# Regrouping the projection tiles that fill the beats of a first attention: one tile ahead of the first scores, one tile a pair later

### What is the reference?

```python
h = _rmsnorm(x, norm_mix[layer])
p = h @ ev_w_in[j]
qa, ka, va = [p[..., i * A_WIDTH:(i + 1) * A_WIDTH].reshape(B, S, A_HEADS, HEAD_DIM) for i in range(3)]
o0 = 3 * A_WIDTH
o1 = o0 + B_Q_RANK        # 768: six tiles of 128, cq0 to cq5
o2 = o1 + B_KV_RANK       # 256: two tiles of 128, ckv0 and ckv1
a_out = _dilated_mixture(qa, ka, va, t5_bias)
b_out = _mla(p[..., o0:o1], p[..., o1:o2], p[..., o2:o2 + B_ROPE], ev_q_gain[j], ev_kv_gain[j],
             ev_w_uq[j], ev_w_ukv[j], cos, sin)
x = x + jnp.concatenate([a_out, b_out], -1) @ ev_w_out[j]

def _mla(c_q, c_kv, k_pe, q_gain, kv_gain, w_uq, w_ukv, cos, sin):
    q = (_rmsnorm(c_q, q_gain) @ w_uq).reshape(B, S, B_HEADS, B_NOPE + B_ROPE)
    kv = (_rmsnorm(c_kv, kv_gain) @ w_ukv).reshape(B, S, B_HEADS, B_NOPE + B_V)
    ...
```

### What does the change do?

The first compressed-key tile `ckv0` leaves the filling of the first pair (40 products become 32) and is computed with the eight half tiles ahead of the first scores. The sixth compressed-query tile `cq5` leaves the filling of the third pair (64 become 56) and opens that of the fourth (16 become 24). The norm of the compressed queries follows in the fourth pair: the sums of its last two tiles go from beats 0 and 1 to beats 1 and 3, its roots from beat 2 to beat 4, its factors and outputs from beats 2 and 3 to beats 4 and 5, and the addition of the roped keys from beat 1 to beat 3. The number of instructions is the same.

```diff
--- before.py
+++ after.py
@@ -1316,10 +1316,10 @@
                 m = e.activation((v_in if kind == "vin" else u)[:, n, :], bank, ACT.Gelu_apprx_tanh)
             copied(p, name, m)
 
-        fill = [Filler([("ckv0", 8), ("ckv1", 8), ("rope", 8), ("v0", 8), ("v1", 8)]),
+        fill = [Filler([("ckv1", 8), ("rope", 8), ("v0", 8), ("v1", 8)]),
                 Filler([("v2", 8), ("v3", 8), ("q2", 8), ("k2", 8)]),
-                Filler([("q3", 8), ("k3", 8)] + [(f"cq{t}", 8) for t in range(QT)]),
-                Filler([(f"key{n}", 2) for n in range(4)] + [(f"value{t}", 2) for t in range(TT)])]
+                Filler([("q3", 8), ("k3", 8)] + [(f"cq{t}", 8) for t in range(QT - 1)]),
+                Filler([(f"cq{QT - 1}", 8)] + [(f"key{n}", 2) for n in range(4)] + [(f"value{t}", 2) for t in range(TT)])]
         queries = Filler([(0, QT), (1, QT)], 6)
         fill2 = [Filler([("v0", 8), ("v1", 8)]), Filler([("v2", 8), ("v3", 8), ("q2", 8), ("k2", 8)]), Filler([("q3", 8), ("k3", 8)])]
         partial = {3: Filler([((0, 0, 4), 4), ((1, 0, 4), 4)]),
@@ -1496,7 +1496,7 @@
                 for i in range(2):
                     m = pe.matmul(k.bank[0:HEADS, 2 + i, :], t5_sb, hot[:, i * 512:(i + 1) * 512], start=True, stop=True)
                 m.then_inc(t5_bias.sem, 1)
-                for name in proj.names[0:8]:
+                for name in proj.names[0:9]:
                     unit(pe, proj, slot, name)
                 for p in range(PAIRS + 1):
                     for b in range(BEATS):
@@ -1512,8 +1512,8 @@
                             norm_kv.sum(pe, 1)
                         if p == 3 and b == 0:
                             norm_q.sum_folded(pe, 0)
-                        if p == 3 and b < 2:
-                            norm_q.sum(pe, 4 + b)
+                        if p == 3 and b in (1, 3):
+                            norm_q.sum(pe, 4 + b // 2)
                 for p in range(PAIRS + 1):
                     for b in range(BEATS):
                         latent.tensor_beat(pe, p, b)
@@ -1592,7 +1592,7 @@
                         if p == 1 and b == 1:
                             norm_kv.root(e, 0)
                             norm_kv.root(e, 1)
-                        if p == 3 and b == 2:
+                        if p == 3 and b == 4:
                             norm_q.root(e, 0)
                             norm_q.root(e, 1)
                         first.scalar_beat(e, p, b)
@@ -1710,16 +1710,16 @@
                             norm_kv.factor(v, b - 2)
                             for t in range(KVT):
                                 norm_kv.out(v, b - 2, t)
-                        if p == 3 and b == 1:
+                        if p == 3 and b == 3:
                             proj.await_done(v, "cq5")
                             after(v, roped_keys, 0)
                             after(v, *proj.copied_at("rope"))
                             v.tensor_tensor(k_heads[64:96, 0, :], rot[64:96, 0, :], rot[64:96, 1, :], ALU.add).then_inc(roped_keys.sem, 1)
-                        if p == 3 and 2 <= b < 4:
-                            norm_q.factor(v, b - 2)
-                        if p == 3 and 2 <= b < 4:
+                        if p == 3 and 4 <= b < 6:
+                            norm_q.factor(v, b - 4)
+                        if p == 3 and 4 <= b < 6:
                             for t in range(QT):
-                                norm_q.out(v, b - 2, t)
+                                norm_q.out(v, b - 4, t)
                 for p in range(PAIRS + 1):
                     for b in range(BEATS):
                         latent.vector_beat(v, p, b)
```

### What does the profiler show before the change?

One profiled execution on the slowest core, in us unless ns is written; L12 is line 12 of the kernel. 1 busy time (PEld: TensorE's weight loads), 2 busy tenths in 40 slices (PEclk: granted clock), 3 DMA queues, 4 the chain that ended last, 5 costly groups with the idle time before them and its releaser, 6 DMA issues. The chain is left out here.

```text
span 2868.0 us, 35950 instructions
## 1 busy us (share of the span) xinstructions
PE 2716.9 (95%) x15102; PEld 1783.4 (62%) x15102; DVE 1132.7 (39%) x2206; ACT 522.7 (18%) x1160; POOL 535.4 (19%) x371
## 2 busy tenths in 40 slices
PE   7998999999999999999999999789969999996998
PEld 4443467777886446888887745788833337872333
DVE  2315633444412233444433265655232135643223
ACT  1324421000001232101001221444011011011011
POOL 1000002333341010244442300011000004431000
PEclk9999999999999999999999999999989999998999
DMA  8110115776222221222122301100279981228994
GB/s 261 72 68 34 44 58 218 270 264 214 82 94 86 88 85 45 78 85 88 66 81 118 111 16 60 39 17 10 117 306 421 421 352 69 84 99 350 421 421 202
DMA packets 70041, 431.11 MB, mean 150 GB/s; under 512 B 8202, under 2 KB 9017, under 8 KB 25720
## 3 DMA queue, kind: packets, MB, share of 16 engines
q1 hardware_dynamic: 65080, 412.48, 37.7%
q0 software_dynamic: 4800, 16.33, 1.6%
HBM read 422.33 MB, written 13.79 MB: 152 GB/s over the span
## 5 line engine op out<-in xcount | busy, mean ns | idle before, releaser
L461 PE MATMUL bank<-h,weight_ring 128*128 128x256 f32 x912 | 218.8, 383 | 1.1 <-DVE arena L385 1.0
L461 PEld LDWEIGHTS bank<-h,weight_ring 128*128 128x128 f32 x912 | 170.5, 190 | 36.9 <-issue 13.3
L1281 PE MATMUL bank<-h,weight_ring 128*128 128x512 f32 (+2 forms) x464 | 183.1, 547 | 5.4 <-DVE h L267 3.4
L3351 PE MATMUL bank<-h,weight_slots 128*128 128x256 f32 (+1 forms) x576 | 174.2, 459 | 0.0
L616 PE MATMUL bank<-arena,weight_ring 128*128 128x256 f32 x704 | 155.0, 379 | 0.0
L3351 PEld LDWEIGHTS bank<-h,weight_slots 128*128 128x128 f32 x576 | 109.7, 193 | 62.6 <-issue 46.8
L2835 PE MATMUL bank<-weight_slots,tokens_T 128*64 128x512 f32 x592 | 146.2, 613 | 1.3 <-issue 1.3
L1281 PEld LDWEIGHTS bank<-h,weight_ring 128*128 128x128 f32 (+1 forms) x464 | 86.8, 193 | 96.3 <-issue 87.7
L616 PEld LDWEIGHTS bank<-arena,weight_ring 128*128 128x128 f32 x704 | 133.7, 190 | 18.6 <-issue 0.4
L461 PE MATMUL bank<-h,arena 128*128 128x256 f32 x608 | 143.6, 379 | 0.0
L461 PEld LDWEIGHTS bank<-h,arena 128*128 128x128 f32 x608 | 115.5, 190 | 15.7
(11 more groups left out here) (549 smaller groups left out, 4482.5 us busy)
## 6 DMA issues: line engine op xcount, KB each, us to landing
arena<-in_ada_w SPq DMA_DIRECT2D x48, 1024.0 KB, 5.7
weight_ring<-in_gu SPq DMA_DIRECT2D x44, 1024.0 KB, 5.0
weight_slots<-in_w_up SPq DMA_DIRECT2D x42, 1024.0 KB, 26.0
weight_slots<-in_w_down SPq DMA_DIRECT2D x34, 1024.0 KB, 21.7
weight_slots<-in_w_gate SPq DMA_DIRECT2D x32, 1024.0 KB, 22.6
weight_ring<-in_w_gate SPq DMA_DIRECT2D x32, 1024.0 KB, 23.1
weight_ring<-in_w_down SPq DMA_DIRECT2D x30, 1024.0 KB, 23.7
weight_ring<-in_down SPq DMA_DIRECT2D x32, 704.0 KB, 4.1
```

The costliest lines, as they stand in the source:

```text
L461: m = pe.matmul(self.bank(q, i), weights[:, c * P:(c + 1) * P], tokens[:, c, :], start=(c == 0), stop=(c == 3))
L1281: m = pe.matmul(out, lhs, rhs, start=(c == 0), stop=(c == last - 1))
L3351: m = pe.matmul(self.bank(n)[:, 0:hi - lo], slot.buf[:, at:at + P], self.h[:, c, lo:hi], start=(c == 0), stop=(c == KT - 1))
```

### How fast was the old version?

| what | before |
|---|---|
| median of 3 runs (lowest to highest) | 2874.38 us (2871.8 to 2876.06) |
| the profiled execution's own time | 2869.82 us |
| its span | 2868.0 us |
| TensorE (PE) busy | 2716.9 us, 95% |
| VectorE (DVE) busy | 1132.7 us, 39% |
| ScalarE (ACT) busy | 522.7 us, 18% |
| GpSimd (POOL) busy | 535.4 us, 19% |
| mean DMA rate | 150 GB/s |

### What did the forecast say?

TensorE was taken to set the pace where the change acts; -4.5 us at the start, -6.9 us in the third pair and 0 in the fourth sum to -11.4 us, giving 2863.5 us, range 2858 to 2870.

### Faster or slower?

The edit hardly moved the run time (-0.44%).

The changed kernel takes 2862.97 us (median of 8 runs, 2853.73 to 2865.67) against 2874.17 us (2871.69 to 2878.84, 8 runs). The ratio is 0.9956 with a 95% interval of 0.9943 to 0.9968: faster by 0.32% to 0.57%, about 9 to 16 us.

A forecast was written before the change was run, and what follows sets the result against it.

The forecast's parts named there:

- The sum and the direction: Whole kernel: -4.5 - 6.9 + 0 = -11.4 us, to 2863.5 us; chance of faster by over 0.2% is 0.82.
- The start: First pair's second scores: key tile ahead covers the table wait and slow passes, 7.8 - 3.3 = about 4.5 us back.
- The third pair: Third pair, where TensorE has no gap: moving one tile of 16 passes out gives 6.9 us.
- The fourth pair: Fourth pair: takes the tile into some 12 us lost to idle and slow clock; about 41.5 us again, no change.
- The waits left over: Fourth pair after the change: two TensorE waits of about 1.5 us and 1 to 2 us of slow passes.
- The slower outcome: Fourth pair: norm halves exposed before transposes, slow passes doubled to 8.6 us; pair 56 us, kernel 2878 us; slower 0.04.
- Nothing was given back later: After the fourth pair: everything later starts when TensorE gets there, so the -11.4 us reaches the end.

### Why was the prediction right, and where a step of it missed?

- **The sum and the direction were right.** A gain of 11.4 us was forecast; the kernel took 2862.97 us, 0.9956 of before (0.9943 to 0.9968), a gain of 9 to 16 us. The gain has three causes: the covered wait for the table (about 5 us), the query norm's steps two beats later (about 5 us), and the query tile's move out of a full stretch into one with idle (under 3 us). The first two are shown by kernels that have them alone, the third by the difference of two traces. That the median lies within 1 us of the forecast is in part luck: the stretches that changed gave 13.2 us in the fastest execution, and the interval is 7 us wide. (11.4 us less than 2874.38 us is 2863.0 us, where the forecast wrote 2863.5.)

- **The start: right mechanism, and the term that was mis-sized.** The forecast was that the key tile ahead of the scores covers the wait for the table and the slow passes behind it, 4.5 us. The first two pairs, from their first pass after the half tiles to the start of the third pair, went from 87.64 to 82.29 us, 5.35 us. With the key tile moved alone they took 82.32 us and the kernel 0.9978 of before; with the old order but a table that is there in time they took 82.62 us, so wait and slow passes cost 5.0 us. The forecast counted five passes of a projection tile between 67.09 and 70.29 us. Only four ran there (x4 in the window from 67.09 to 69.80 us in the last section), and the fifth starts at 70.29 us; so one pass of 0.43 us less is to be set against the time, and the cost comes to about 5 us.

- **The third pair: right.** One tile less, 16 passes at 0.43 us: 6.9 us forecast, 67.89 to 61.03 us measured. TensorE has no gap in either. The forecast read this from the pair's last 51.6 us, and it holds for the whole pair.

- **The fourth pair: right total, but what makes the room was not told apart.** The forecast took the tile and the later norm together: the 12 us that waits and slow passes cost shrink to about 5, the tile's 6.9 us fill the room, the pair stays about 41 us, and the whole gain stands as the 6.9 us that the tile takes out of the pair before. The pair took 40.03 us. But with only the norm's steps two beats later and no tile moved, it already fell from 41.02 to 35.74 us and the kernel to 0.9983 of before (0.9973 to 0.9993). In the order before, copies of transposes on VectorE stood behind the norm's two halves, some 6 us each, and TensorE waited 2.61 and 3.86 us for them and ran slow afterwards; two beats later, two pairs of copies go first. Against that pair of 35.74 us, the tile costs the fourth pair 4.3 us and saves the third 6.9 us. So most of the gain that the sum enters under the tile comes from the norm's place; what the tile adds to it is 2.6 us.

- **The waits left over were forecast somewhat too long.** Two waits of about 1.5 us and 1 to 2 us of slow passes were expected; the trace shows 0.87 and 1.08 us, and a granted clock of 1.00 in the stretch, where it was 0.88.

- **The slower outcome that the forecast named** needed both halves of the norm to stand bare before the transposes, with 56 us for the fourth pair. It put the slow passes at 8.6 us by doubling; twice the 5.0 us that it had read for the pair is 10.0, and nothing measured here gives the 8.6. Both halves still stand ahead of copies (the third pair of copies starts at 225.23 us, behind the first half's six outputs, which run from 222.84 us for 2.46 us), but TensorE has mixes and filling to run meanwhile, part of it filling that the tile has pushed back: the two waits are 1.95 us together, against 2.92 us with the later norm and no tile. The Trainium skill, page "TensorE: Matmul & The Clock Gate", section "Architectural detail: the array is 16× 32×32, not 1× 128×128", calls the queues of ScalarE and VectorE strictly first in, first out; the trace agrees, as that copy never passes the norm's outputs.

- **Nothing was given back later.** Behind the fourth pair the program takes 2613.68 us after and 2614.61 us before, so the 13.2 us of the first to fourth pair reach the end in this execution. This part varies by 7 us between traces of kernels that all have it unchanged, so a small loss could hide in it. The span of the profiled execution fell by 16.1 us, as the work ahead of the first scores, which the change leaves alone, also took 1.97 us less in it.

### What carries over to other kernels?

When the pacing engine waits for a copy, look first at what stands ahead of that copy on its own engine: moving a norm whose outputs are not needed yet behind some of the copies was worth 5.3 us here with no work moved, twice what moving the tile added. A wait for a load at a pipeline's start can be covered with work that has to be done anyway, and its price is the wait plus the slow passes behind it. When a change moves work and an order together, run the order alone before crediting the work.

### What did the runs show of the hardware?

The price of a short wait on TensorE. With the old order of work and a table that is there in time, the first two pairs took 82.62 us. In the kernel before, a wait of 2.69 us made them 87.64 us, 5.0 us more; with only the query tile and the norm moved, a wait of 2.72 us in the same place gave 89.21 us, 6.6 us more; with only the norm later, a wait of 1.57 us gave 86.58 us, 4.0 us more. What each costs beyond its wait is passes at 0.85 us instead of 0.43 after the wait, and for how long varies between runs of the same code. Windows of the kernel before show the clock: the scores right behind the wait, the slow passes, and the passes after them (us, busy us of each engine, granted clock, DMA):

```profile
65.15:67.09 1.94, 1.94 (x4) 0.59 (x4) 1.26 (x4) 0.00 (x0) 0.00 (x0) 0.84 1.03 433
67.09:69.80 2.71, 2.71 (x4) 1.17 (x4) 0.70 (x2) 0.00 (x0) 0.00 (x0) 0.50 1.02 429
70.30:72.90 2.60, 2.60 (x7) 0.94 (x5) 0.00 (x0) 1.53 (x3) 0.00 (x0) 1.00 0.02 9
```

TensorE idled 2.69 us, resumed at a mean of 0.84, and ran the next four passes at 0.50, the lower level of 1.2 GHz; from 70.30 us on it had the upper level again. The Trainium skill, page "TensorE: Matmul & The Clock Gate", section "What's actually happening", has the clock at 1.2 or 2.4 GHz by how busy the engine has been; the two spacings, one twice the other, agree. In the changed kernel the fourth pair's waits of 0.87 and 1.08 us left the granted clock at 1.00.
